# A hybrid decoder step on eight cores: another order of gate reads, scans and projections

**Profile.** How to read it: one execution, slowest core, us unless ns; L and a number is a source line. 1 busy time by engine, 2 the same in 40 slices (tenths; PEclk the granted TensorE clock), 3 DMA queues, 4 the chain that set the end, 5 groups by cost and what they waited for, 6 DMA issues and landing times.

```text
span 322.5 us, 5697 instructions; the slowest of 8 cores (318.8 to 322.5 us)
## 1 busy us (share of the span) xinstructions
PE 284.9 (88%) x2166; PEld 237.6 (74%) x2166; DVE 127.5 (40%) x301; ACT 82.5 (26%) x119; POOL 10.4 (3%) x43
## 2 busy tenths in 40 slices
PE   1489899999598796999659799999999999999992
PEld 0356565555355466779559799999999989899991
DVE  3044458285524739438840444111111111211146
ACT  2145652024844474479010130000000000000001
POOL 2000000011002001000000000000000000000000
PEclk9997999999969799899958999999999999999997
DMA  7999999999946007079999999987787885850001
GB/s 166 304 327 320 353 316 329 319 334 352 331 185 260 2 0 262 0 270 318 325 313 334 338 348 337 350 302 268 265 290 269 295 278 198 291 205 3 0 2 69
DMA packets 12747, 79.25 MB, mean 246 GB/s; under 512 B 1440, under 2 KB 3632, under 8 KB 6704
## 3 DMA queue, kind: packets, MB, share of 16 engines
q1 hardware_dynamic: 12400, 78.51, 72.1%
q10 hardware_dynamic: 288, 0.35, 0.3%
q0 software_dynamic: 32, 0.02, 0.0%
HBM read 78.02 MB, written 0.85 MB: 245 GB/s over the span
## 4 chain that ended last, share of the span: by engine, by line
PE 73%; DVE 9%; issue 6%; ACT 5%; DMA 4%; SPq 1%; DVEq 1%; ACTq 0%
PE psum L627 19%; PE psum L643 18%; PE psum L429 12%; PE psum L604 6%; PE psum L476 5%; PE psum L448 5%; PE psum L487 4%; DMA xin<-x 4%; DVE xc L958 2%; PE psum L516 2%; DVE rs L1019 1%; ACT L669 1%; DVE row L928 1%; DVE ig L994 1%; SPq L305 1%
## 5 line engine op out<-in xcount | busy, mean ns | idle before, releaser
L429 PE MATMUL psum<-hm,w_xr_sb 128*128 128x344 f32 x192 | 66.5, 496 | 0.2 <-issue 0.2
L627 PE MATMUL psum<-hf,ring 128*128 128x138 f32 x512 | 63.2, 280 | 0.0
L627 PEld LDWEIGHTS psum<-hf,ring 128*128 128x128 f32 x512 | 61.5, 189 | 0.8 <-issue 0.8
L643 PE MATMUL psum<-hidden,ring 128*128 128x136 f32 x512 | 61.8, 279 | 0.0
L643 PEld LDWEIGHTS psum<-hidden,ring 128*128 128x128 f32 x512 | 60.4, 190 | 0.1
L429 PEld LDWEIGHTS psum<-hm,w_xr_sb 128*128 128x128 f32 x192 | 39.0, 209 | 23.1 <-issue 8.9
L1157 DVE TENSOR_TENSOR pre<-psum,rs 128x272 f32<-128x272 f32 x16 | 7.1, 442 | 81.9 <-PE psum L627 81.7
L814 ACT ACTIVATE sq_own<-x 128x408 f32<-128x408 f32 (+1 forms) x3 | 1.5, 506 | 120.0 <-DVE x L1033 120.0
L487 PE MATMUL psum<-hm,ring 128*128 128x138 f32 x192 | 25.1, 294 | 2.8 <-DVEq L966 2.8
L487 PEld LDWEIGHTS psum<-hm,ring 128*128 128x128 f32 x192 | 24.5, 200 | 3.9 <-issue 3.8
L476 PE MATMUL psum<-xc,gates_sb 128*128 128x346 f32 x48 | 18.2, 521 | 6.2 <-ACTq L732 3.6
(11 more groups left out here) (134 smaller groups left out, 207.6 us busy)
## 6 DMA issues: line engine op xcount, KB each, us to landing
ring<-pieces SPq DMA_DIRECT2D x32, 1024.0 KB, 10.0
ring<-pieces SPq DMA_DIRECT2D x15, 2048.0 KB, 18.8
xin<-x SPq DMA_DIRECT2D x8, 516.0 KB, 15.5
ring<-scales SPq DMA_DIRECT2D x8, 512.0 KB, 12.6
w_xr_sb<-w_xr SPq DMA_DIRECT2D x8, 256.0 KB, 18.9
x<-x SPq DMA_DIRECT2D x1, 544.0 KB, 19.7
y<-y_out SPq DMA_DIRECT2D x2, 272.0 KB, 2.1
gates_sb<-gates SPq DMA_DIRECT2D x1, 512.0 KB, 19.3
```

The costliest lines, as they stand in the source:

```text
L429: last = mm(bank[:, i, :], w_xr[:, k, P * j:P * j + P], hm[:, k, XG * i:XG * i + XG], start=k == 0, stop=k == KD - 1)
L627: last = mm(bank_at(6 + b % 2)[:, EXT * c:EXT * c + EXT], w[:, k, P * c:P * c + P], hf[:, k, :], start=k == 0 and (b > 0 or c == 0), stop= ...
L643: last = mm(out_tile(o), w[:, c, P * o:P * o + P], hidden[:, b % 2, c, :], start=b == 0 and c == 0 and o % 3 == 0, stop=final and c == 1, ...
```

**Old kernel.**

| | us |
|---|---|
| median of 3 runs (lowest, highest) | 345.0 (322.94, 346.48) |
| profiled execution, its own time | 324.01 |
| its span, slowest core (all cores) | 322.5 (318.8 to 322.5) |
| busy: TensorE, its weight loads | 284.9, 237.6 |
| busy: VectorE, ScalarE, GpSimd | 127.5, 82.5, 10.4 |
| moved by DMA | 79.25 MB, mean 246 GB/s |

**Reference program.**

```python
def rg_lru(x, h0, w_ra, b_ra, w_ri, b_ri, lru_l, pos0):
    r = jax.nn.sigmoid(block_diag(x, w_ra, b_ra))
    i = jax.nn.sigmoid(block_diag(x, w_ri, b_ri))
    log_a = LRU_C * r * jax.nn.log_sigmoid(lru_l)
    a = jnp.exp(log_a)
    mult = jnp.sqrt(-jnp.expm1(2.0 * log_a))          # 1 at position 0
    bterm = mult * i * x                              # first one plus a * h0
    h = scan(h = a * h + bterm)                       # along the tokens

# one layer; prompt (1 x 1024 tokens) and samples (8 x 8 tokens)
ada = silu(c) @ w_ada + b_ada
sh_m, sc_m, gt_m, sh_f, sc_f, gt_f = split(ada, 6)
hm = rms_norm(x, g_mix) * (1 + sc_m) + sh_m
xr, yg, u, v = split(hm @ w_in)                       # 512 columns each
xc = causal_conv(xr)                                  # width 4
rg_out = rg_lru(xc, ...) * gelu(yg)
sg_out = u * (w_s @ layer_norm(v) + b_s)              # chunks of 128 tokens, 8 heads
merged = concat(rms_norm(rg_out, g_rg), rms_norm(sg_out, g_sg))
x = x + gt_m * (merged @ w_out)
hf = rms_norm(x, g_ffn) * (1 + sc_f) + sh_f
x = x + gt_f * (relu(hf @ w_ff1) ** 2 @ w_ff2)
y = rms_norm(x, g_final)
```

**Change tried.** It does the following:

- In the gates' stage ScalarE reads tile 1's first gate before tile 0's square and the second before the root's table load. The reads of the two gates become functions of their own with semaphores of their own; the first tap of tile 2 stands right behind root 0.
- The scan writes into its own input xc instead of rr, and the copies of the state read xc.
- VectorE takes the gate inputs of tiles 0 and 1 earlier, scan 0 after the row of tile 2, v's scaling before scan 2, and scan input 3 after the statistics of v.
- On TensorE the second half of sh_f stands behind yg instead of ahead of it, and the second half of u behind the mixing. TensorE gets 25 small products of a constant with itself in the first pauses.
- ScalarE scales x ahead of squaring it; the series for the decay on VectorE moves behind the first two rows; root reciprocals are taken one by one among the shift vector's steps.
- Slots and the load order follow: yg is loaded ahead of the second half of sh_f. The gated product of the recurrent branch and its squares come ahead of those of u's second half.

The diff, cut to its core:

```diff
...
 PLACES = [(("sh_m", 0), 2), (("sh_m", 1), 3), (("gt_m", 0), 0), (("gt_m", 1), 1), (("v", 0), 2), (("sc_f", 0), 3),
-          (("sc_f", 1), 0), (("sh_f", 0), 1), (("sh_f", 1), 3), (("yg", 0), 0), (("u", 0), 1), (("out", 0), 3),
-          (("out", 1), 2), (("ff", 0), 4), (("ff", 1), 0), (("ff", 2), 1), (("ff", 3), 5), (("ff", 4), 6),
-          (("ff", 5), 3), (("ff", 6), 2), (("ff", 7), 4), (("ff", 8), 0), (("gt_f", 0), 1), (("ff", 9), 5),
-          (("ff", 10), 6), (("gt_f", 1), 3), (("ff", 11), 2), (("ff", 12), 4), (("ff", 13), 0), (("ff", 14), 5),
+          (("sc_f", 1), 0), (("sh_f", 0), 1), (("yg", 0), 3), (("sh_f", 1), 0), (("u", 0), 1), (("out", 0), 0),
+          (("out", 1), 2), (("ff", 0), 4), (("ff", 1), 3), (("ff", 2), 1), (("ff", 3), 5), (("ff", 4), 6),
+          (("ff", 5), 0), (("ff", 6), 2), (("ff", 7), 4), (("ff", 8), 3), (("gt_f", 0), 1), (("ff", 9), 5),
+          (("ff", 10), 6), (("gt_f", 1), 0), (("ff", 11), 2), (("ff", 12), 4), (("ff", 13), 3), (("ff", 14), 5),
           (("ff", 15), 6)]
...
           ("v0", (6,)), ("v1", (7,)), ("gr3", (3, 4, 5)), ("sh_f", (6,)), ("gi3", (3, 4, 5)), ("vt", (2,)),
-          ("vts", (7,)), ("yg0", (0,)), ("yg1", (1,)), ("u0", (0,)), ("u1", (1,)), ("mixs", (6,)), ("mix", (2,)),
+          ("vts", (7,)), ("yg0", (0,)), ("yg1", (1,)), ("u0", (7,)), ("mixs", (6,)), ("mix", (2,)), ("u1", (0,)),
           ("ss_sg", (7,)), ("out", (3, 4, 5)), ("ss_rg", (6,)), ("ss_o", (0,)), ("y", (3, 4, 5)), ("gt_f", (1,)),
...
         w_xr_in = [sem(f"w_xr_in{i}") for i in range(8)]
-        names = """cond_in par_in gates_in ws_in bs_in ln_in x1_in v_stored y_stored tails_stored consts_set ws_masked
+        names = """r_done i_done cond_in par_in gates_in ws_in bs_in ln_in x1_in v_stored y_stored tails_stored consts_set ws_masked
             cond_half silu_tanh silu_ready params_made strip_kept gain_ready x_scaled smp_scaled x_sq x_sq_added x_rstd
             own_rstd half_done sh_ready strip_s_kept shift_ready row_step row_fixed row_kept first_tap_done tap_done
-            lam_step lam_exp gate_act ix_done decay_done act_chain q_done a_kept root_done term_done seeded scan_done
+            lam_step lam_exp ix_done decay_done act_chain q_done a_kept root_done term_done seeded scan_done
             h_kept yg_scaled gelu_done v_scaled v_done u_scaled v_stat v_std_done v_norm sg_step sg_done rg_done sg_sq
...
                 pool.wait_ge(S["scan_done"], j + 1)
-                g.tensor_copy(RG[:, j, 0:CHUNK], rr[:, b, SEQ - CHUNK:SEQ])
-                g.tensor_copy(RG[:, j, CHUNK:OWN], rr[:, b, SCAN_SMP:SCAN_SMP + TB])
-                g.tensor_copy(tails[:, j, 6:7], rr[:, b, SEQ - 1:SEQ])
-                g.tensor_copy(tails[:, j, 7:8], rr[:, b, SCAN_SMP + TB - 1:SCAN_SMP + TB]).then_inc(S["h_kept"], 1)
+                g.tensor_copy(RG[:, j, 0:CHUNK], xc[j][:, SEQ - CHUNK:SEQ])
+                g.tensor_copy(RG[:, j, CHUNK:OWN], xc[j][:, SCAN_SMP:SCAN_SMP + TB])
+                g.tensor_copy(tails[:, j, 6:7], xc[j][:, SEQ - 1:SEQ])
+                g.tensor_copy(tails[:, j, 7:8], xc[j][:, SCAN_SMP + TB - 1:SCAN_SMP + TB]).then_inc(S["h_kept"], 1)
...
+            def warm(n):
+                for _ in range(n):
+                    mm(bank_at(5)[:, 0:P], mean_x[:], mean_x[:], start=True, stop=True)
             def inputs(j, *ks):
...
             pe.wait_ge(S["consts_set"], 8)
+            warm(10)
             pe.wait_ge(S["silu_ready"], 1)
+            warm(4)
             scale_strips(0)
+            warm(3)
             scale_turn(0)
+            warm(5)
             scale_strips(1)
+            warm(3)
+            scale_turn(1)
             inputs(0, 0)
-            scale_turn(1)
+            scale_strips(2)
             inputs(1, 0)
-            scale_strips(2)
+            scale_turn(2)
             inputs(0, 1)
-            scale_turn(2)
             inputs(1, 1)
+            scale_strips(3)
             inputs(0, 2)
-            scale_strips(3)
-            inputs(0, 3)
             scale_turn(3)
             inputs(1, 2)
+            inputs(0, 3)
             scale_strips(4)
...
             scale_turn(4)
-            inputs(0, 4, 5)
+            inputs(0, 4)
             inputs(1, 4)
+            inputs(0, 5)
+            inputs(1, 5)
             sum_x(0)
             sum_x(1)
-            inputs(1, 5)
+            inputs(0, 6)
             sum_x(2)
-            inputs(0, 6, 7)
             vector_half("sh_m", 0)
+            inputs(0, 7)
             vector_half("sh_m", 1)
...
             shift_turn()
-            inputs(2, 1, 2)
-            vector_half("gt_m", 0)
+            inputs(2, 1, 2, 3)
             pe.wait_ge(S["gates_in"], 16)
             pe.wait_ge(S["consts_set"], 13)
-            inputs(2, 3)
             gate_product("gr", 0, 0)
+            vector_half("gt_m", 0)
+            gate_product("gi", 1, 0)
+            inputs(2, 4)
             vector_half("gt_m", 1)
-            gate_product("gi", 1, 0)
-            inputs(2, 4, 5)
             gate_product("gr", 0, 1)
-            inputs(2, 6)
+            inputs(2, 5)
             gate_product("gi", 1, 1)
-            inputs(2, 7)
+            inputs(2, 6, 7)
             vector_half("sc_f", 0)
...
             v_by_token("vts", CHUNK, TB)
-            vector_half("sh_f", 1)
             project_pair("yg", 0)
             project_pair("yg", 1)
+            vector_half("sh_f", 1)
             project_pair("u", 0)
-            project_pair("u", 1)
             mix_tokens("mixs", 1, TB)
             mix_tokens("mix", 0, CHUNK)
+            project_pair("u", 1)
             sum_own("ss_sg", sq_own, JB, mean_h, {0: (S["sg_sq"], 1)})
...
-            scale_x(0)
-            scale_x(1)
-            square_x(0)
-            square_x(1)
-            for q in (1, 2):
-                square_x(2 * q)
+            for q in range(3):
                 scale_x(2 * q)
                 scale_x(2 * q + 1)
+                square_x(2 * q)
                 square_x(2 * q + 1)
             square_x(6)
+            scale_x(6)
             square_x(7)
-            scale_x(6)
             scale_x(7)
...
-            def gate_values(j):
+            def gate_r(j):
                 b = j % 2
                 if j >= 2:
-                    act.wait_ge(S["h_kept"], j - 1)
-                for name, dst, bias in (("gr", rr, half_ra), ("gi", ig, half_ri)):
-                    when_full(act, f"{name}{j}")
-                    s.activation(groups(dst[:, b, 0:3 * GG], GG), three(f"{name}{j}", GG), ACT.Tanh,
-                                 bias=bias[:, j:j + 1], scale=0.5).then_inc(S["gate_act"], 1)
-                    act.wait_ge(S["gate_act"], 2 * j + 1 + (name == "gi"))
-                    act.sem_inc(free_of(f"{name}{j}"), 1)
+                    act.wait_ge(S["q_done"], j - 1)
+                when_full(act, f"gr{j}")
+                s.activation(groups(rr[:, b, 0:3 * GG], GG), three(f"gr{j}", GG), ACT.Tanh, bias=half_ra[:, j:j + 1],
+                             scale=0.5).then_inc(S["r_done"], 1)
+                act.wait_ge(S["r_done"], j + 1)
+                act.sem_inc(free_of(f"gr{j}"), 1)
+            def gate_i(j):
+                b = j % 2
+                if j >= 2:
+                    act.wait_ge(S["term_done"], j - 1)
+                when_full(act, f"gi{j}")
+                s.activation(groups(ig[:, b, 0:3 * GG], GG), three(f"gi{j}", GG), ACT.Tanh, bias=half_ri[:, j:j + 1],
+                             scale=0.5).then_inc(S["i_done"], 1)
+                act.wait_ge(S["i_done"], j + 1)
+                act.sem_inc(free_of(f"gi{j}"), 1)
...
                 act.wait_ge(S["lam_step"], LAM_STEPS)
+                if j >= 2:
+                    act.wait_ge(S["scan_done"], j - 1)
                 s.activation(aa[:, b, 0:SCAN_W], rr[:, b, 0:SCAN_W], ACT.Exp, scale=decay[:, j:j + 1],
...
                              bias=decay_n[:, j:j + 1]).then_inc(S["act_chain"], 1)
+            def square_a(j):
+                b = j % 2
                 act.wait_ge(S["ix_done"], j + 1)
                 s.activation(ig[:, b, 0:SCAN_W], aa[:, b, 0:SCAN_W], ACT.Square).then_inc(S["act_chain"], 1)
-                table_of(ACT.Sqrt)
...
             first_tap(1)
-            gate_values(0)
+            gate_r(0)
+            gate_i(0)
             decays(0)
+            gate_r(1)
+            square_a(0)
+            gate_i(1)
+            table_of(ACT.Sqrt)
             roots(0)
+            first_tap(2)
             table_of(ACT.Tanh)
-            gate_values(1)
             decays(1)
-            first_tap(2)
+            square_a(1)
+            table_of(ACT.Sqrt)
             roots(1)
             table_of(ACT.Tanh)
-            gate_values(2)
+            gate_r(2)
+            gate_i(2)
             decays(2)
             first_tap(3)
+            square_a(2)
+            with_shift(vT, vT, T_V, ACT.Identity, S["v_scaled"], S["v_done"])
+            gate_r(3)
+            table_of(ACT.Sqrt)
```

(90 more changed lines are left out.)

**Effect.** The kernel now needs 10.1% more time.

The changed kernel took 356.47 us in the median of 4 runs (354.34 to 369.54). The ratio to the kernel before is 1.1006, with a 95% interval of 1.0841 to 1.1172: slower by 10%. In every execution of the changed kernel two or more cores ran the feed-forward stage at a low granted clock (0.81 in the trace, by their mean clock in the others), and the executions of the kernel before that the ratio uses (322.94 and 324.81 us) had, by their times, none such. In the slowest, 369.54 us, all eight cores were low, four of them at a mean clock of 0.797 to 0.816 with 363.6 to 368.0 us; no trace shows that execution, so where it lost the further 12 us is not known.

A forecast was written before the change was run, and what follows sets the result against it. Ahead of 127 us TensorE was taken as busy nearly all the time, with gains only in waits and low clock: 3.6 + 1.5 + 3 + 1 + 1.5 = 10.6 us off 324.0, say 314 us, range 305 to 334.

The forecast's parts named there:

- Starting point: Whole kernel: 10.6 us taken off a profiled 324.0 us; the range's upper end allows for earlier times up to 346.5.
- Reading tile 1's first gate ahead of the table load: Gates' stage: TensorE's 3.6 us wait for ScalarE to read tile 1's first gate out of the banks goes.
- Taps of tile 2: Gates' stage: TensorE's 2.6 us wait for these taps shrinks by 1.5 us, since scan 0 now stands ahead on VectorE.
- Clock in the gates' stage: 88 to 119 us: without the first wait, 3 of the 4.7 us lost at clock 0.84 to 0.86 come back.
- The 2.8 us wait behind the turned vector stays.: Gates' stage: no gain at this TensorE wait, because row, scan input, taps and turn keep their order.
- a promised 8.1 us in the gates' stage: Gates' stage: the gains of 3.6 us (gate read), 1.5 us (tile 2's taps) and 3 us (clock) together.
- Front: 20 to 45 us, clock 0.93: small products in the pauses may give 1 us; later squares cost nothing.
- Tail: Last projection to output product, 9.5 us with 4.4 waiting for squares of gated u: a gain of 1.5 us.
- scan 3 holding VectorE until the same point: Tail: scan 3 keeps VectorE as long as before, so the gain is taken as 1.5 us.
- u's second half behind the mixing: Tail: only this half's scaling and half of the gating then follow the mixing; 1.5 us gained.
- The named way to a slower end: 332 us: output weights wait for sh_f's later half, and scan 0 ahead of taps 2 starves TensorE; slower had 0.07.

**Why the prediction was wrong.**

The main cause of the measured 10% is TensorE's low clock in the feed-forward stage (25.7 of the 33.1 us that the slowest core lost), and the change is not shown to bring it. The smaller part, 7.4 us on that core and 7.6 in the mean of the cores at full clock, is the change's own: the prediction forecast a gain of 10.6 us and left out three new orders that cost 9.9. In the profiled execution four of eight cores were granted 0.81 from 175 to 195 us on, for some 140 us. The slowest core, at this level, needed 181.1 us from the output product to the end, where it had needed 155.4 us at full clock with the same 1256 matmuls. The kernel before shows the same level in 18 of 25 executions, with its cores then at 346.6 us instead of 320.1; the two executions it is compared by (322.94 and 324.81 us) had, by their times, no such core. The change's own part is the rest: 327.7 against 320.1 us on cores at full clock (ratio 1.024), and 353.3 against 346.6 us on cores at the low level. A like ratio of all-full-clock executions of the changed kernel could not be had, since none of its 12 was one; whether it draws the level more often than the kernel before stays open.

What was tried as a cause of the level and was not one: the 25 small constant products (left out, cores still fell; added to the kernel before, three of four executions had none), and the 7.5 us pause ahead of the mixing (in two executions of a kernel that has it no core fell; one of them has a trace, and the pause is 7.5 us on all its eight cores).

The level agrees in size with what the Trainium skill states in "TensorE: Matmul & The Clock Gate", section "Seeing it yourself": a peak-current limit of 13/16 = 0.81 of full speed under dense matmuls. It says that the limit takes the whole die once a third core of that die starts dense matmuls. The runs differ: pairs of cores fell, such as 0, 1, 6 and 7 with 2 to 5 at 1.00 beside them, although all eight issued the same matmuls, and in the profiled execution of the kernel before none fell: the mean clock over the whole kernel was 0.952 to 0.958 on all eight.

Step by step:

- Starting point. The prediction subtracted 10.6 us from a profiled 324.0 that had no core at the low level, forecast 314, and only stretched the range to 334. The kernel before had been measured at 345.0 and 346.48 us in two of its three times, where its cores at the low level end. The step failed: the level is worth 26 us, was put at nothing in the likeliest case, and fell in every execution of the changed kernel.
- Reading tile 1's first gate ahead of the table load, 3.6 us. Right in mechanism: TensorE does not wait for tile 1's first gate any more. But a wait of 1.3 us for the read of tile 2's first gate came instead, which stands on ScalarE behind root 1 and its two table loads. Net 2.3 us.
- Taps of tile 2, 1.5 us of 2.6. Right: 1.3 us are left.
- Clock in the gates' stage, 3 us. Right for its stretch: from 88 to 119 us it is 1.00 on all eight cores, where on core 1 it had been 0.84 to 0.86. It was paid elsewhere: 0.55 to 0.78 from 69.4 to 77 us, where it had been 1.00.
- "The 2.8 us wait behind the turned vector stays." It became 5.2 us. TensorE came 3.3 us earlier to a point that VectorE sets (row, scan input, taps, turn), but the turn came only 0.9 us earlier, and v's second half started at 124.37 instead of 125.26 us on core 2: of a promised 8.1 us in the gates' stage 0.9 arrived there, and 1.5 in the mean of the eight cores. VectorE's own order stayed, as the prediction said. ScalarE's did not: it now takes the first tap of tile 3, for which it idles 3.6 us, ahead of the square of tile 2, and VectorE waits 2.4 us for that square ahead of the taps. Before, VectorE went from the row to the product that needs the square without idle time. That this order costs the 2.4 us is read from the trace; no run puts it back.
- Front, 1 us from the small products. The clock of 20 to 45 us had been 0.93 or lower on four cores and 1.00 on the other four; after, it is 0.95 on core 1 and 1.00 on the rest, and it is 1.00 on all eight with the small products left out. Added to the kernel before they gain 1.6 us; in the changed kernel nothing clear, 327.9 without and 327.7 us with them. Why they gain in one and not in the other is not shown. TensorE did reach the turn of the shift vector 2.4 us earlier in the mean of the cores, and the next step took that back.
- The move of the series for the decay, which the diff puts behind the first two rows, was left out of the sum. Twelve dependent steps of 0.17 us, 0.27 us apart, now stand between the rows and the shift on VectorE, and add 2.0 us from the turn of the shift vector to the first gate product (10.4 instead of 8.4 us). TensorE idles 4.1 us there and then runs the first gate product in 3.8 instead of 2.0 us. With the series back early the 8.4 us return, the idle time falls to 2.1 us, and the full-clock cores ended at 324.6 instead of 327.7 us. Before, the steps lay in pauses of VectorE. The other 2 us of idle time are the length of the first half of gt_m, 1.93 us, which TensorE formed in this place before and which the diff moves behind the gate product; no run puts it back.
- Tail, a gain of 1.5 us, with scan 3 holding VectorE until the same point. It holds it longer: on core 2 it ends at 157.75 instead of 155.47 us, 33.4 instead of 30.2 us after v's second half starts. And what the prediction did not see stands right behind it: the turn of sh_f, which frees the bank of the mixing. TensorE waits 7.5 us. From v's second half to the output product the tail takes 48.2 instead of 39.7 us, a loss of 8.5 us where a gain was forecast. With the turn alone put ahead of the scan, 3.6 us came back.
- Tile 3's new order was not priced either. ScalarE takes the shifts of v, which wait for TensorE, ahead of root 2 and its two table loads, and VectorE takes scan input 3 behind the statistics of v. VectorE then waits 5.1 us for the root and 3.3 us for v by token. With the old order of tile 3 on both engines, on top of the early turn, the full-clock cores ended at 321.1 instead of 324.1 us.
- u's second half behind the mixing was taken as the gain of the tail. With the early turn, moving it back ahead changed nothing (324.6 against 324.1 us): the wait only moved from the mixing to the sum of squares, where it was 8.1 us.
- The named way to a slower end, 332 us by late output weights and scan 0 ahead of the taps, was not the one. The output product waits 2.2 us for its merged input from VectorE and for no transfer, and the taps of tile 2 cost 1.3 us. That the range's upper end stood at 334 and the time was over it is owed to the low level alone: without it the changed kernel's cores end near 328 us.

With the turn, tile 3's order and the series all put back the full-clock cores end at 317.8 us, 2.3 us under the kernel before. That is what the rest of the change is worth, the small products included: about a fifth of the 10.6 us forecast.

**What to carry to other kernels.**

A wait that the diff removes is worth only what the next shared point lets through: follow each saved microsecond to where another engine sets the time (here from a bank wait, which went, to the turn of a vector behind VectorE's taps, which came only 0.9 us earlier). When short steps are moved "out of the way", find which engine and which tile stand behind their new place, and for each bank that a late stage uses, where on the queue the instruction stands that frees it. And if the measured times of one kernel already fall into two groups, forecast for each group, and compare cores of like granted clock, and one core with itself, before explaining a difference: in the kernel before, scan 3 starts on the eight cores of one execution between 151.8 and 155.3 us.

**What the runs showed of the hardware.**

The 0.81 level falls on pairs of neighbouring cores (0 and 1, 2 and 3, 4 and 5, 6 and 7), on any number of pairs from none to all four, with the same kernel on the same chip; in the profiled execution here core 0's clock was 0.81 from its first full-speed matmuls at about 180 us, in another execution cores 2, 3, 6 and 7 were at 1.00 until about 190 us and then fell. In the first the four cores came back to 1.00 near 325 to 330 us, when the four cores at full clock had ended their matmuls (at 320 to 323 us, each core's time counted from its own start); in the other they stayed at 0.81 until their last ones, though the others had ended at 326 to 329 us. What decides which pairs fall was not found. How often it came differed by chip: 10 of 11 executions of the kernel before on one, 2 of 7 on another.

Behind a pause of 4.1 us for the first taps the clock was 0.61 over 7.6 us, so partly at 1.2 instead of 2.4 GHz, and the six matmuls of the first gate product took 3.80 us instead of 1.99. Behind the same pause they took 2.57 to 3.80 us on the eight cores of one execution (the changed kernel with the early turn and both halves of u ahead of the mixing). A pause of 2.1 us can be enough: with the series early the same six took 1.98 to 3.46 us on eight cores behind it. Cores that run the same program end up to 3.3 us apart, 325.5 to 328.8 us among the four at full clock in the profiled execution, and 318.8 to 322.5 us in the kernel before, which has no pause there.
